# A latent-attention stage: split operands for the weighted sums, four query tiles gathered, normalising on GpSimd, projections issued in halves

## The chip, the core and the metric

The kernel runs on one core of one Trainium2 chip. The core has five engines with a program each: TensorE (PE, with its weight loads listed apart as PEld), VectorE (DVE), ScalarE (ACT), GpSimd (POOL) and SyncE (SP, which issues DMAs). They run their own instructions in order and wait for one another by semaphores. The metric is the device time of one execution in microseconds (us), lower is better.

## The reference, cut to what matters

Two blocks follow one another on a sequence of 1024 rows of width 1024: a gated linear attention layer with a dilated-window attention layer, then a differential attention layer with a multi-head latent attention (MLA) layer. The change touches the MLA layer alone, and in it what stands from the projections of a head to its weighted sum:

```python
q = (_rmsnorm(q_a, q_a_norm_g) @ w_q_b).reshape(b, s, MLA_HEADS, MLA_NOPE + MLA_ROPE)
...
kv = (_rmsnorm(c_kv, kv_a_norm_g) @ w_kv_b).reshape(b, s, MLA_HEADS, MLA_NOPE + MLA_V)
k_nope, v = kv[..., :MLA_NOPE], kv[..., MLA_NOPE:]
...
    sc = (jnp.einsum('bqhd,bkhd->bhqk', qn, k_nope, preferred_element_type=f32)
          + jnp.einsum('bqhr,bkr->bhqk', qp, k_pe, preferred_element_type=f32)) * scale
    p = jax.nn.softmax(sc, axis=-1)
    return jnp.einsum('bhqk,bkhd->bqhd', p.astype(v.dtype), v)
...
o = o.reshape(b, s, MLA_WIDTH) * jax.nn.silu(z)
```

There are 8 heads, 1024 keys and 1024 queries, and 128 value columns in a head. All data is float32.

## The kernel before

The program is a row of phases, each a block in which every engine has its own program, with all engines meeting at the end of a block. `mla_phase` is the last phase but one; behind it stands `out_phase` with number 3. Most products are made from split operands: a float32 tensor `x` is held as `x_hi` (rounded to the type float32r) and `x_lo` (the rest, float32r too), and a product is three matmuls of 512 columns, hi by hi, hi by lo and lo by hi (`project_half`, L132 to L134). The weighted sum of the MLA heads is the exception: it multiplies float32 by float32.

`mla_phase` first rotates the positional part of the queries for all heads (its front, with the buffers `swp` and `q_pe`), and projects the first head. Then it does 8 heads, written for each engine as `head(i, u, last)`, two to a round of a loop and the last two written out. A head works in 8 query tiles `n` of 128 rows:

- TensorE computes `scores(n)` (10 matmuls, L2187 to L2192) into one of two halves of the PSUM tensor `at`, tile after tile by turns.
- VectorE takes the row maximum (L2343) and its negative multiple `nm` (L2345).
- ScalarE takes the exponential into a buffer `p`, with the row sum `den` from the same instruction (L2282).
- VectorE takes the reciprocal `rd` (L2337) and normalises the row tile in place (L2339).
- TensorE turns the tile in 8 transposes, `turn_p(n)` (L2208), into the PSUM bank `g.pj[:, 0, :]`, of which there is one.
- ScalarE copies it to `p_t` (L2293), and `output(n)` multiplies it by `v` in 8 matmuls of 128 columns (L2216) into `out`, which is `g.pj[:, 1, :]`.

The values of a head come as `v_t` with rows and columns exchanged and are turned by `turn_v` (L2198) and copied to `v` by ScalarE (L2286). While a head ends, TensorE projects the next head's queries into the first half of `at` (`project_q`, 18 matmuls), its keys into the second half (`project_k`, 12) and its values into the bank that `turn_p` uses (`project_v`, 12). ScalarE and VectorE split the queries and keys into `q_hi`, `q_lo`, `k_hi`, `k_lo` (`take_q`, `take_kv`, `lower_q`, `lower_k`); VectorE multiplies the head's result by the gate (L2351). GpSimd splits the weights of later heads (`split_slot`, L108 and L110).

Nothing orders the work but the order in which the instructions of an engine are written, and the semaphores: `m.exps` counts exponentials, `m.t_done` turned tiles, `m.pt_evac` tiles taken out of the PSUM bank, `m.p_ready` normalised tiles, `m.pv_done` weighted sums, `m.lo_ready` split keys.

Of the kernel before, what the change touches and what calls it, by code (L numbers as in the profile page):

```python
# [20 lines left out]
F32 = mybir.dt.float32  # L21
F32R = mybir.dt.float32r
I32 = mybir.dt.int32
ALU = mybir.AluOpType
# [3 lines left out]
P = 128  # L28
# [2071 lines left out]
def mla_phase(nc, g):  # L2100
# [5 lines left out]
    with ExitStack() as ctx:  # L2106
        sb = lambda n, shape, dt=F32: ctx.enter_context(nc.sbuf_tensor("mla_" + n, shape, dt))
        q_hi, q_lo, k_hi, k_lo = (g.x_hi[:, j, :] for j in range(4))
        pe_both = g.x_lo
        p, pt = sb("p", [P, 2, S]), sb("p_t", [P, 2, S])  # L2110
        v, v_t = sb("v", [P, NT, P]), sb("v_t", [P, S])
        swp, q_pe = p, pt
        own = (slice(0, MLA_ROPE), slice(MLA_ROPE, P))
        mx, nm, den, rd = sb("max", [P, 2]), sb("neg_max", [P, 2]), sb("den", [P, 2]), sb("rden", [P, 2])
        names = ("swapped cosined turned pe_ready pe_hi_ready hi_ready lo_ready proj_done vt_done vt_copied v_ready s_done nm_ready exps p_ready "
                 "t_done pt_evac pv_done o_taken").split()
        m = semaphores(nc, "mla_", names)
        block = ctx.enter_context(nc.Block())
        at = g.at
# [16 lines left out]
        @block.gpsimd  # L2136
        def _(pool):
            for j in range(PAIRS):
                if j % 2 == 0:
                    split_slot(nc, pool, g, s0 + 2 + j // 2, 0)  # L2140
                pool.wait_ge(m.swapped, j + 1)
                nc.gpsimd.tensor_tensor(swp[:, j % 2, :], swp[:, j % 2, :], g.sin[:, :], ALU.mult).then_inc(m.turned, 1)
            with pool.Fori(0, PAIRS) as i:
                for u in range(2):
                    split_slot(nc, pool, g, s0 + 4 + u, i * 2)

        @block.tensor
        def _(pe):
            def project(bank, u, k_tiles, first_block, signal):
                for half in range(2):  # L2150
                    project_half(nc, g, bank[:, cols[half]], u, half, g.lat_hi, g.lat_lo, k_tiles, first_block, signal=signal if half else None)

            def project_q(u):
                project(q_bank, u, range(N_Q), 0, m.proj_done)

            def project_k(u):
                project(k_bank, u, range(N_Q, N_Q + N_KV), N_Q, m.proj_done)
# [17 lines left out]
            def head(i, u, last):  # L2175
                h = i * 2 + u

                def scores(n):
                    if n == 0:
                        pe.wait_ge(m.lo_ready, h + 1)  # L2180
                    elif n >= 2:
                        pe.wait_ge(m.exps, h * NT + (n - 1))
                    tile = slice(n * P, (n + 1) * P)
                    for half in range(2):
                        c = cols[half]
                        dst = at[:, (n % 2) * S:(n % 2 + 1) * S][:, c]
                        nc.tensor.matmul(dst, q_hi[:, tile], k_hi[:, c], start=True, stop=False)  # L2187
                        nc.tensor.matmul(dst, q_hi[:, tile], k_lo[:, c], start=False, stop=False)
                        nc.tensor.matmul(dst, q_lo[:, tile], k_hi[:, c], start=False, stop=False)
                        q_rot = pe_both[:, h, tile]  # L2190
                        nc.tensor.matmul(dst, q_rot, g.k_pe_hi[:, c], start=False, stop=False)
                        mm = nc.tensor.matmul(dst, q_rot, g.k_pe_lo[:, c], start=False, stop=True)  # L2192
                    mm.then_inc(m.s_done, 1)

                def turn_v():
                    pe.wait_ge(m.vt_copied, h + 1)
                    for t in range(NT):
                        mm = nc.tensor.transpose(v_bank[:, t * P:(t + 1) * P], v_t[:, t * P:(t + 1) * P], g.ident[:, :])  # L2198
                    mm.then_inc(m.vt_done, 1)

                def turn_p(n):
                    pe.wait_ge(m.p_ready, h * NT + (n + 1))
                    if n == 0:
                        pe.wait_ge(m.v_ready, h + 1)
                    else:
                        pe.wait_ge(m.pt_evac, h * NT + n)
                    for t in range(NT):
                        mm = nc.tensor.transpose(g.pj[:, 0, t * P:(t + 1) * P], p[:, n % 2, t * P:(t + 1) * P], g.ident[:, :])  # L2208
# [36 lines left out]
        def _(act):  # L2245
# [27 lines left out]

            def head(i, u, last):
                h = i * 2 + u
                for n in range(NT + 1):
                    if n < NT:
                        b = n % 2
                        if n >= 2:
                            act.wait_ge(m.t_done, h * NT + (n - 1))  # L2280
                        act.wait_ge(m.nm_ready, h * NT + (n + 1))
                        nc.scalar.activation(p[:, b, :], at[:, b * S:(b + 1) * S], ACT.Exp, bias=nm[:, b:b + 1],  # L2282
                                             scale=SCALE, accum_out=den[:, b:b + 1]).then_inc(m.exps, 1)
                        if n == 0:
                            act.wait_ge(m.vt_done, h + 1)
                            nc.scalar.copy(v[:, :, :].rearrange("p t d -> p (t d)"), v_bank).then_inc(m.v_ready, 1)  # L2286
                    elif not last:
                        take_q(h + 1)
                    if n >= 1:
                        act.wait_ge(m.t_done, h * NT + n)  # L2290
                        if n >= 3:
                            act.wait_ge(m.pv_done, h * NT + (n - 2))
                        nc.scalar.copy(pt[:, (n - 1) % 2, :], g.pj[:, 0, :]).then_inc(m.pt_evac, 1)  # L2293
                if not last:
                    take_kv(h + 1)

# [5 lines left out]
        def _(dve):  # L2302
# [27 lines left out]

            def head(i, u, last):
                h = i * 2 + u
                for n in range(NT + 1):
                    if n >= 1:
                        b = (n - 1) % 2
                        dve.wait_ge(m.exps, h * NT + n)
                        nc.vector.reciprocal(rd[:, b:b + 1], den[:, b:b + 1])  # L2337
                        dve.drain()
                        nc.vector.tensor_scalar(p[:, b, :], p[:, b, :], rd[:, b:b + 1], None, ALU.mult).then_inc(m.p_ready, 1)  # L2339
                    if n < NT:  # L2340
                        b = n % 2
                        dve.wait_ge(m.s_done, h * NT + (n + 1))
                        nc.vector.tensor_reduce(mx[:, b:b + 1], at[:, b * S:(b + 1) * S], AX.X, ALU.max)  # L2343
                        dve.drain()
                        nc.vector.tensor_scalar(nm[:, b:b + 1], mx[:, b:b + 1], -SCALE, None, ALU.mult).then_inc(m.nm_ready, 1)  # L2345
                if not last:
                    lower_q(h + 1)
                    lower_k(h + 1)
                dve.wait_ge(m.pv_done, h * NT + NT)
# [200 lines left out]
```

## Time and profile before

| | |
|---|---|
| median of 3 runs | 3019.07 us (3018.03 to 3022.44) |
| the profiled execution, its own time | 3015.28 us |
| its span, from the first to the last instruction | 3013.5 us |
| PE busy over the span | 2809.1 us (93%) |
| DVE, ACT, POOL busy | 1501.9 us (50%), 1185.2 us (39%), 951.4 us (32%) |
| mean granted clock of TensorE | 0.967 of full speed |
| the eight MLA heads, from the first scores to the last gate product | 2493.48 to 2899.61 us of the span |

Busy shares are means over stages that have different limits. What the change is worth has to be read in the stretch of the heads, from which engine waits there and for whom. The granted clock is a share of 2.4 GHz; 0.50 is 1.2 GHz.

### The profile page before, as it was taken

How to read it: one execution, taken by the hardware profiler on the slowest of the kernel's cores; microseconds unless marked ns; L12 is line 12 of the kernel's file. 1: busy time of each engine (PE TensorE's matmuls, PEld its weight loads, DVE VectorE, ACT ScalarE, POOL GpSimd, SP SyncE). 2: the span in 40 equal slices, each digit the busy share in tenths (PEclk: the TensorE clock that was granted, in tenths of full speed). 3: DMA queues.
4: the chain of work that ended last, by engine and by line, in shares of the span. 5: the costliest groups of instructions: out<-in, count | busy, mean ns of one | idle time of the engine just before them, and what ended most of it. 6: DMA issues, size and time to landing. Idle time of an engine off the chain costs nothing. (4 is left out here: it accounts for less than half of the span.)

```text
span 3013.5 us, 38793 instructions
## 1 busy us (share of the span) xinstructions
PE 2809.1 (93%) x14702; PEld 2303.8 (76%) x14702; DVE 1501.9 (50%) x1968; ACT 1185.2 (39%) x1974; POOL 951.4 (32%) x490
## 2 busy tenths in 40 slices
PE   7999997899999999978799999999699979999988
PEld 5887785678888888866577778777486768888876
DVE  6765565704544154456455565566642334444343
ACT  4133222424444244524345545555522334444431
POOL 3553452055344533330333333233021340000020
PEclk9999998999999999988899999999899989999999
DMA  4224323111100100031211111011041110000021
GB/s 155 91 77 132 118 70 118 63 49 36 36 28 29 49 29 28 29 120 42 65 36 43 42 29 43 29 43 35 24 144 36 42 42 15 8 15 8 15 84 56
DMA packets 57305, 162.33 MB, mean 54 GB/s; under 512 B 8400, under 2 KB 10064, under 8 KB 57168
## 3 DMA queue, kind: packets, MB, share of 16 engines
q1 hardware_dynamic: 49968, 134.17, 13.9%
q10 hardware_dynamic: 7200, 26.22, 2.7%
q8 instruction: 99, 1.62, 0.2%
q14 instruction: 38, 0.31, 0.0%
HBM read 133.99 MB, written 17.99 MB: 50 GB/s over the span
## 5 line engine op out<-in xcount | busy, mean ns | idle before, releaser
L108 POOL TENSOR_SCALAR w_hi<-w_raw 128x1024 fp32r<-128x1024 f32 x126 | 138.6, 1100 | 1467.7 <-PE pj L134 525.2
L110 POOL TENSOR_TENSOR w_lo<-w_raw,w_hi 128x1024 fp32r<-128x1024 f32 x126 | 309.9, 2459 | 19.3 <-issue 5.6
L1257 PE MATMUL pj<-x_hi,w_hi 128*128 128x512 f32 x688 | 285.2, 415 | 3.0 <-ACT swa_swapped L1388 3.0
L1259 PE MATMUL pj<-x_hi,w_lo 128*128 128x512 f32 x688 | 269.5, 392 | 0.0
L1258 PE MATMUL pj<-x_lo,w_hi 128*128 128x512 f32 x688 | 269.2, 391 | 0.0
L132 PE MATMUL pj<-x_hi,w_hi 128*128 128x512 f32 x544 | 220.0, 404 | 11.5 <-DVE gate_cumsum L550 7.5
L1704 PE MATMUL pj<-x_hi,w_hi 128*128 128x512 f32 x496 | 216.2, 436 | 7.1 <-ACT da_raw L1819 7.1
L134 PE MATMUL pj<-x_hi,w_lo 128*128 128x512 f32 x544 | 213.7, 393 | 0.0
L133 PE MATMUL pj<-x_lo,w_hi 128*128 128x512 f32 x544 | 213.6, 393 | 0.0
L1706 PE MATMUL pj<-x_hi,w_lo 128*128 128x512 f32 x496 | 195.6, 394 | 0.0
L1705 PE MATMUL pj<-x_lo,w_hi 128*128 128x512 f32 x496 | 195.0, 393 | 0.0
L1935 DVE TENSOR_REDUCE da_neg_max<-at 128x1 f32<-128x1024 f32 x128 | 150.6, 1217 | 85.6 <-PE at L1732 85.4
L782 PE MATMUL pj<-x_hi,out_w_hi 128*128 128x512 f32 x384 | 153.1, 399 | 0.0
L1257 PEld LDWEIGHTS pj<-x_hi,w_hi 128*128 128x128 f32 x688 | 130.5, 190 | 29.0 <-issue 3.6
L1259 PEld LDWEIGHTS pj<-x_hi,w_lo 128*128 128x128 f32 x688 | 129.6, 188 | 28.4
L783 PE MATMUL pj<-x_lo,out_w_hi 128*128 128x512 f32 x384 | 150.3, 391 | 0.0
L784 PE MATMUL pj<-x_hi,out_w_lo 128*128 128x512 f32 x384 | 150.1, 391 | 0.0
L1258 PEld LDWEIGHTS pj<-x_lo,w_hi 128*128 128x128 f32 x688 | 129.9, 189 | 24.7
L782 PE MATMUL pj<-x_hi,w_hi 128*128 128x512 f32 x176 | 87.2, 495 | 61.1 <-DVE x_lo L929 33.6
L1490 DVE TENSOR_TENSOR swa_q<-pj,swa_cos 128x512 f32<-128x512 f32 x60 | 41.3, 689 | 202.0 <-PE pj L1259 201.5
L1841 ACT COPY da_p_t<-pj 128x512 f32<-128x512 f32 x128 | 74.8, 585 | 168.2 <-PE pj L1740 163.9
L862 ACT ACTIVATE out_squares<-o_t 128x512 f32<-128x512 f32 x64 | 40.5, 633 | 253.1 <-DVE o_t L950 119.9
(352 smaller groups left out, 6730.3 us busy)
## 6 DMA issues: line engine op xcount, KB each, us to landing
w_raw<-w_slots SPq DMA_DIRECT2D x158, 512.0 KB, 3.5
o_t<-ada_t ACTq DMA_DIRECT2D x24, 512.0 KB, 3.6
ada_row<-ada_t ACTq DMA_DIRECT2D x24, 512.0 KB, 3.6
x_res<-o_t SPq DMA_DIRECT2D x24, 512.0 KB, 2.7
o_t<-x_res SPq DMA_DIRECT2D x24, 512.0 KB, 6.5
da_swapped<-da_raw SPq DMA_DIRECT2D x64, 128.0 KB, 2.3
o_t<-x_t SPq DMA_DIRECT2D x4, 1024.0 KB, 9.2
o_t<-x_t SPq DMA_DIRECT2D x8, 512.0 KB, 7.4
```

The source lines that it names most:

```text
L110: nc.gpsimd.tensor_tensor(g.w_lo[:, u, :], g.w_raw[:, u, :], g.w_hi[:, u, :], ALU.subtract)\
L132: nc.tensor.matmul(dst, w_hi, x_hi[:, k, cols], start=(j == 0), stop=False)
L133: nc.tensor.matmul(dst, w_hi, x_lo[:, k, cols], start=False, stop=False)
L134: mm = nc.tensor.matmul(dst, w_lo, x_hi[:, k, cols], start=False, stop=(j == n - 1))
L782: nc.tensor.matmul(dst, w_hi[:, w], g.x_hi[:, k, cols[half]], start=(k == 0), stop=False)
L1257: nc.tensor.matmul(proj(half), g.w_hi[:, u, w], g.x_hi[:, k, cols[half]], start=(k == 0), stop=False)
L1258: nc.tensor.matmul(proj(half), g.w_hi[:, u, w], g.x_lo[:, k, cols[half]], start=False, stop=False)
L1259: mm = nc.tensor.matmul(proj(half), g.w_lo[:, u, w], g.x_hi[:, k, cols[half]], start=False, stop=(k == KT - 1))
L1704: nc.tensor.matmul(proj(half), g.w_hi[:, u, w], g.x_hi[:, k, cols[half]], start=(k == 0), stop=False)
L1705: nc.tensor.matmul(proj(half), g.w_hi[:, u, w], g.x_lo[:, k, cols[half]], start=False, stop=False)
L1706: mm = nc.tensor.matmul(proj(half), g.w_lo[:, u, w], g.x_hi[:, k, cols[half]], start=False, stop=(k == KT - 1))
L1935: nc.vector.tensor_reduce(nm[:, col:col + 1], map_banks(c), AX.X, ALU.max, negate=True).then_inc(m.nm_ready, 1)
```

## The change

1. The weighted sum takes split operands. `v` becomes `v_hi` and `v_lo`, the turned tile becomes `pt_hi` and `pt_lo`, each of them gathered over four query tiles (512 columns). `output(half)` does 24 matmuls of 512 columns once per four tiles, where `output(n)` did 8 float32 matmuls of 128 columns for every tile.
2. ScalarE's copy of the turned tile writes `pt_hi` (`take_p`), and VectorE then subtracts it from the PSUM bank into `pt_lo` (`lower_p`). The bank is free for the next `turn_p` when VectorE has subtracted. VectorE makes `v_lo` in the same way.
3. The normalising product moves from VectorE to GpSimd (`normalize`); GpSimd's split of a weight slot stands behind the third tile of a head.
4. The orders change: ScalarE takes the high part of tile n - 2 ahead of the exponential of tile n, TensorE turns tile n - 2 behind `scores(n)` (before: tile n - 1), and the next head's query and key projections are issued in halves of 512 columns around the last two turns.
5. The front has buffers of its own, the exponentials go to the memory of the rotation tables, the high parts to the unused half of `x_hi`.

```diff
-        p, pt = sb("p", [P, 2, S]), sb("p_t", [P, 2, S])
-        v, v_t = sb("v", [P, NT, P]), sb("v_t", [P, S])
-        swp, q_pe = p, pt
+        with ExitStack() as front:
+            swp, q_pe = (front.enter_context(nc.sbuf_tensor("mla_front_" + n, [P, 2, S], F32)) for n in ("swapped", "q_pe"))
+        v_t, v_hi, v_lo = sb("v_t", [P, S]), sb("v_hi", [P, NT, P], F32R), sb("v_lo", [P, NT, P], F32R)
+        pt_hi, pt_lo = g.x_hi[:, 4:8, :].rearrange("p a (b q) -> p (a b) q", q=HALF), sb("p_t_lo", [P, NT, HALF], F32R)
+        p = (g.cos, g.sin)
...
+            def normalize(h, n):
+
+                b = n % 2
+                pool.wait_ge(m.rd_ready, h * NT + (n + 1))
+                nc.gpsimd.tensor_scalar(p[b][:, :], p[b][:, :], rd[:, b:b + 1], 0.0, ALU.mult, ALU.add).then_inc(m.p_ready, 1)
+
+            for h in range(MLA_HEADS):
+                for n in range(NT):
+                    normalize(h, n)
+                    if n == 2:
+                        split_slot(nc, pool, g, s0 + 4 + h % 2, h - h % 2)
...
-                def output(n):
-                    pe.wait_ge(m.pt_evac, h * NT + (n + 1))
-                    if n == 0:
+                def output(half):
+
+                    pe.wait_ge(m.pt_evac, h * NT + (4 * half + 4))
+                    if half == 0:
                         pe.wait_ge(m.o_taken, h + 1)
+                    dst = out[:, cols[half]]
                     for t in range(NT):
-                        mm = nc.tensor.matmul(out[:, n * P:(n + 1) * P], v[:, t, :], pt[:, n % 2, t * P:(t + 1) * P],
-                                              start=(t == 0), stop=(t == NT - 1))
+                        nc.tensor.matmul(dst, v_hi[:, t, :], pt_hi[:, t, :], start=(t == 0), stop=False)
+                        nc.tensor.matmul(dst, v_hi[:, t, :], pt_lo[:, t, :], start=False, stop=False)
+                        mm = nc.tensor.matmul(dst, v_lo[:, t, :], pt_hi[:, t, :], start=False, stop=(t == NT - 1))
                     mm.then_inc(m.pv_done, 1)
...
                 scores(1)
-                turn_p(0)
                 for n in range(2, NT):
                     scores(n)
-                    output(n - 2)
-                    turn_p(n - 1)
+                    if n == 6:
+                        output(0)
+                    turn_p(n - 2)
                 if not last:
                     pe.wait_ge(g.w_ready, h + (s0 + 4))
                     pe.wait_ge(m.exps, h * NT + (NT - 1))
-                    project_q(1 - u)
-                output(NT - 2)
+                    project_q(1 - u, (0,))
+                turn_p(NT - 2)
+                if not last:
+                    project_q(1 - u, (1,))
+                    pe.wait_ge(m.exps, h * NT + NT)
+                    project_k(1 - u, (0,))
                 turn_p(NT - 1)
                 if not last:
-                    pe.wait_ge(m.exps, h * NT + NT)
-                    project_k(1 - u)
-                output(NT - 1)
+                    project_k(1 - u, (1,))
+                output(1)
...
+                def take_p(n):
+
+                    act.wait_ge(m.t_done, h * NT + (n + 1))
+                    if n % 4 == 0:
+                        act.wait_ge(m.pv_done, h * 2 + n // 4)
+                    nc.scalar.copy(pt_hi[:, :, (n % 4) * P:(n % 4 + 1) * P], g.pj[:, 0, :].rearrange("p (t q) -> p t q", q=P)).then_inc(m.pt_high, 1)
...
+                    dve.wait_ge(m.pt_high, h * NT + (n + 1))
+                    own_cols = slice((n % 4) * P, (n % 4 + 1) * P)
+                    nc.vector.tensor_tensor(pt_lo[:, :, own_cols], g.pj[:, 0, :].rearrange("p (t q) -> p t q", q=P),
+                                            pt_hi[:, :, own_cols], ALU.subtract).then_inc(m.pt_evac, 1)
...
+                    elif n == NT and not last:
+                        lower_q(h + 1)
+                    if n >= 2:
+                        lower_p(n - 2)
                 if not last:
-                    lower_q(h + 1)
                     lower_k(h + 1)
```

The order of the instructions shows in three places. The first is VectorE from the first reciprocal of a head to the end of its second or third maximum. Before, with `mla_max` the maximum, `mla_neg_max` its multiple and `mla_rden` the reciprocal:

```order
L2337 RECIPROCAL mla_rden<-mla_den 128x1
L2339 TENSOR_SCALAR mla_p<-mla_p,mla_rden 128x1024
L2342 REGISTER_ALU
L2343 TENSOR_REDUCE mla_max<-at 128x1
L2345 TENSOR_SCALAR mla_neg_max<-mla_max 128x1
```

In the changed kernel the same place reads so (`mla_p_t_lo` is `pt_lo`, and `x_hi` behind `pj` is `pt_hi`):

```order
L2367 RECIPROCAL mla_rden<-mla_den 128x1
L2369 REGISTER_ALU
L2370 TENSOR_TENSOR mla_v_lo<-pj,mla_v_hi 128x1024
L2374 REGISTER_ALU
L2375 TENSOR_REDUCE mla_max<-at 128x1
L2377 TENSOR_SCALAR mla_neg_max<-mla_max 128x1
L2367 RECIPROCAL mla_rden<-mla_den 128x1
L2374 REGISTER_ALU
L2375 TENSOR_REDUCE mla_max<-at 128x1
L2377 TENSOR_SCALAR mla_neg_max<-mla_max 128x1
L2360 TENSOR_TENSOR mla_p_t_lo<-pj,x_hi 128x8x128
```

The normalising product is gone, the low part of the values stands ahead of the second maximum, and the low part of tile 0 behind the third.

The second place is VectorE at the end of a head. Before (`x_hi` behind `at` is the split of the next head's queries and then keys, `o_t` the gate product):

```order
L2337 RECIPROCAL mla_rden<-mla_den 128x1
L2339 TENSOR_SCALAR mla_p<-mla_p,mla_rden 128x1024
L2324 ISA
L2325 TENSOR_TENSOR x_hi<-at,x_hi 128x1024
L2328 REGISTER_ALU
L2329 TENSOR_TENSOR x_hi<-at,x_hi 128x1024
L2351 ISA
L2351 TENSOR_TENSOR o_t<-o_t,pj 128x1024
```

In the changed kernel:

```order
L2360 TENSOR_TENSOR mla_p_t_lo<-pj,x_hi 128x8x128
L2367 RECIPROCAL mla_rden<-mla_den 128x1
L2347 ISA
L2348 TENSOR_TENSOR x_hi<-at,x_hi 128x1024
L2360 TENSOR_TENSOR mla_p_t_lo<-pj,x_hi 128x8x128 x2
L2351 REGISTER_ALU
L2352 TENSOR_TENSOR x_hi<-at,x_hi 128x1024
```

The low parts of tiles 6 and 7 stand behind the split of the next head's queries (L2348) and ahead of that of its keys (L2352).

The third place is ScalarE in the middle of a head. Before (`mla_p_t` is the turned tile):

```order
L2281 REGISTER_ALU
L2282 ACTIVATE mla_p,mla_den<-at,mla_neg_max 128x1024
L2293 COPY mla_p_t<-pj 128x1024
L2281 REGISTER_ALU
L2282 ACTIVATE mla_p,mla_den<-at,mla_neg_max 128x1024
```

In the changed kernel (`rope_cos` and `rope_sin` are the two buffers of the exponentials):

```order
L2309 REGISTER_ALU
L2310 ACTIVATE rope_sin,mla_den<-at,mla_neg_max 128x1024
L2299 REGISTER_ALU
L2300 CAST x_hi<-pj 128x8x128
L2309 REGISTER_ALU
L2310 ACTIVATE rope_cos,mla_den<-at,mla_neg_max 128x1024
```

The copy behind an exponential was that of the tile one earlier; now the cast between two exponentials is that of tile n - 2, ahead of the exponential of tile n.

## Rows read from the trace of the kernel before

**Rows 1.** The page, part 1: busy time, share of the span, instructions.

```profile
PE 2809.1 (93%) x14702; PEld 2303.8 (76%) x14702; DVE 1501.9 (50%) x1968; ACT 1185.2 (39%) x1974; POOL 951.4 (32%) x490
```

**Rows 2.** Busy time by engine in one head; then PEclk, DMA share, GB/s.

```profile
2597.50:2648.80 51.30, 50.57 (x324) 44.85 (x323) 21.76 (x35) 21.42 (x28) 3.42 (x2) 1.00 0.04 11
```

**Rows 3.** TensorE's waits over the eight heads (total us, times, longest).

```profile
PE pj L2208 <- DVE mla_p L2339: 4.8, 8, 0.6
PE pj L2216 <- ACT mla_p_t L2293: 2.2, 2, 1.1
```

**Rows 4.** Timeline of TensorE in that head: start, duration, then the instruction.

```profile
2597.53 0.39 PE L2187 MATMUL at<-x_hi 128*128 128x512 f32 x1
...
2599.80 1.04 PE L2198 MATMUL pj<-ident,mla_v_t 128*128 128x128 f32 x8
...
2603.78 1.09 PE L2208 MATMUL pj<-ident,mla_p 128*128 128x128 f32 x8 [0.62 <-DVE mla_p L2339]
2604.63 0.47 PE L2187 MATMUL at<-x_hi 128*128 128x512 f32 x1
...
2607.29 2.05 PE L2216 MATMUL pj<-mla_p_t,mla_v 128*128 128x128 f32 x16
2609.18 1.04 PE L2208 MATMUL pj<-ident,mla_p 128*128 128x128 f32 x8
2609.97 0.48 PE L2187 MATMUL at<-x_hi 128*128 128x512 f32 x1
...
2612.34 1.95 PE L2216 MATMUL pj<-mla_p_t,mla_v 128*128 128x128 f32 x16
2614.12 1.04 PE L2208 MATMUL pj<-ident,mla_p 128*128 128x128 f32 x8
...
2648.76 0.39 PE L2187 MATMUL at<-x_hi 128*128 128x512 f32 x1
```

**Rows 5.** Timeline of ScalarE in that head.

```profile
2601.50 1.12 ACT L2282 ACTIVATE mla_p<-at,mla_neg_max 128x1024 f32<-128x1024 f32 x1 [2.75 <-DVE mla_neg_max L2345]
...
2606.23 1.01 ACT L2293 COPY mla_p_t<-pj 128x1024 f32<-128x1024 f32 x1
```

**Rows 6.** Timeline of VectorE, the end of the head before and that head.

```profile
2594.26 1.22 DVE L2329 TENSOR_TENSOR x_hi<-at,x_hi 128x1024 fp32r<-128x1024 f32 x1 [4.17 <-ACT x_hi L2270]
...
2600.01 1.23 DVE L2343 TENSOR_REDUCE mla_max<-at 128x1 f32<-128x1024 f32 x1 [3.40 <-PE at L2192]
2601.31 0.15 DVE L2345 TENSOR_SCALAR mla_neg_max<-mla_max 128x1 f32<-128x1 f32 x1
2602.73 0.16 DVE L2337 RECIPROCAL mla_rden<-mla_den 128x1 f32<-128x1 f32 x1 [1.27 <-ACT mla_p L2282]
2602.97 0.75 DVE L2339 TENSOR_SCALAR mla_p<-mla_p,mla_rden 128x1024 f32<-128x1024 f32 x1
```

**Rows 7.** ScalarE's copies by line L470: minimum, median, maximum ns.

```profile
L470 ACT COPY gla_v<-at x8: 991/1004/1020, 96.2 to 426.5; 128x1024 f32<-128x1024 f32 x8
```

**Rows 8.** GpSimd's groups over the heads: busy us, mean ns of one.

```profile
L110 POOL TENSOR_TENSOR w_lo<-w_raw,w_hi 128x1024 fp32r<-128x1024 f32 x8 | 19.0, 2373 | 1.2 <-issue 1.1
L108 POOL TENSOR_SCALAR w_hi<-w_raw 128x1024 fp32r<-128x1024 f32 x8 | 8.5, 1062 | 344.3 <-PE pj L134 344.3
```

**Rows 9.** Timeline of TensorE behind a wait, at the first head's start.

```profile
2493.48 0.50 PE L2187 MATMUL at<-x_hi 128*128 128x512 f32 x1 [2.89 <-DVE x_hi L2329]
...
2494.69 0.63 PE L2192 MATMUL at<-mla_k_pe_lo,x_lo 128*128 128x512 f32 x1
...
2498.26 0.47 PE L2187 MATMUL at<-x_hi 128*128 128x512 f32 x1
```

**Rows 10.** TensorE's busy time and granted clock, stretches of another phase with waits.

```profile
2115.00:2120.00 5.00, 3.38 (x26) 1.00 0.00 0
2135.00:2140.00 5.00, 2.44 (x19) 0.93 0.02 3
2140.00:2145.00 5.00, 5.00 (x30) 0.73 0.00 0
```

More of the change, by code:

```diff
@@ L2109, in mla_phase @@
         pe_both = g.x_lo
-        p, pt = sb("p", [P, 2, S]), sb("p_t", [P, 2, S])
-        v, v_t = sb("v", [P, NT, P]), sb("v_t", [P, S])
-        swp, q_pe = p, pt
+        with ExitStack() as front:
[3 more added lines that the diff above has]
+        p = (g.cos, g.sin)
         own = (slice(0, MLA_ROPE), slice(MLA_ROPE, P))
         mx, nm, den, rd = sb("max", [P, 2]), sb("neg_max", [P, 2]), sb("den", [P, 2]), sb("rden", [P, 2])
-        names = ("swapped cosined turned pe_ready pe_hi_ready hi_ready lo_ready proj_done vt_done vt_copied v_ready s_done nm_ready exps p_ready "
-                 "t_done pt_evac pv_done o_taken").split()
+        names = ("swapped cosined turned pe_ready pe_hi_ready hi_ready lo_ready proj_done vt_done vt_copied vh_ready v_ready s_done nm_ready exps rd_ready p_ready "
+                 "t_done pt_high pt_evac pv_done o_taken").split()
         m = semaphores(nc, "mla_", names)
@@ L2142, in _, with project, project_q, project_k @@
                 nc.gpsimd.tensor_tensor(swp[:, j % 2, :], swp[:, j % 2, :], g.sin[:, :], ALU.mult).then_inc(m.turned, 1)
-            with pool.Fori(0, PAIRS) as i:
-                for u in range(2):
-                    split_slot(nc, pool, g, s0 + 4 + u, i * 2)
+            def normalize(h, n):
[7 more added lines that the diff above has]
+                        split_slot(nc, pool, g, s0 + 4 + h % 2, h - h % 2)
         @block.tensor
         def _(pe):
-            def project(bank, u, k_tiles, first_block, signal):
-                for half in range(2):
+            def project(bank, u, k_tiles, first_block, signal, halves=(0, 1)):
+                for half in halves:
                     project_half(nc, g, bank[:, cols[half]], u, half, g.lat_hi, g.lat_lo, k_tiles, first_block, signal=signal if half else None)
[L2153 to L2157, printed above, removed]
+            def project_q(u, halves=(0, 1)):
+                project(q_bank, u, range(N_Q), 0, m.proj_done, halves)
+            def project_k(u, halves=(0, 1)):
+                project(k_bank, u, range(N_Q, N_Q + N_KV), N_Q, m.proj_done, halves)
             def project_v(u):
@@ L2207, in turn_p @@
                     for t in range(NT):
-                        mm = nc.tensor.transpose(g.pj[:, 0, t * P:(t + 1) * P], p[:, n % 2, t * P:(t + 1) * P], g.ident[:, :])
+                        mm = nc.tensor.transpose(g.pj[:, 0, t * P:(t + 1) * P], p[n % 2][:, t * P:(t + 1) * P], g.ident[:, :])
                     mm.then_inc(m.t_done, 1)
-                def output(n):
-                    pe.wait_ge(m.pt_evac, h * NT + (n + 1))
-                    if n == 0:
+                def output(half):
+                    pe.wait_ge(m.pt_evac, h * NT + (4 * half + 4))
+                    if half == 0:
                         pe.wait_ge(m.o_taken, h + 1)
+                    dst = out[:, cols[half]]
                     for t in range(NT):
-                        mm = nc.tensor.matmul(out[:, n * P:(n + 1) * P], v[:, t, :], pt[:, n % 2, t * P:(t + 1) * P],
-                                              start=(t == 0), stop=(t == NT - 1))
+                        nc.tensor.matmul(dst, v_hi[:, t, :], pt_hi[:, t, :], start=(t == 0), stop=False)
+                        nc.tensor.matmul(dst, v_hi[:, t, :], pt_lo[:, t, :], start=False, stop=False)
+                        mm = nc.tensor.matmul(dst, v_lo[:, t, :], pt_hi[:, t, :], start=False, stop=(t == NT - 1))
                     mm.then_inc(m.pv_done, 1)
@@ L2275, in head @@
                 h = i * 2 + u
-                for n in range(NT + 1):
+                def take_p(n):
[3 more added lines that the diff above has]
+                    nc.scalar.copy(pt_hi[:, :, (n % 4) * P:(n % 4 + 1) * P], g.pj[:, 0, :].rearrange("p (t q) -> p t q", q=P)).then_inc(m.pt_high, 1)
+                for n in range(NT + 2):
+                    if n >= 2:
+                        take_p(n - 2)
                     if n < NT:
@@ L2285, in head @@
                             act.wait_ge(m.vt_done, h + 1)
-                            nc.scalar.copy(v[:, :, :].rearrange("p t d -> p (t d)"), v_bank).then_inc(m.v_ready, 1)
-                    elif not last:
+                            nc.scalar.copy(v_hi[:, :, :].rearrange("p t d -> p (t d)"), v_bank).then_inc(m.vh_ready, 1)
+                    elif n == NT and not last:
                         take_q(h + 1)
[L2289 to L2293, printed above, removed]
                 if not last:
@@ L2332, in head, with lower_p @@
                 h = i * 2 + u
-                for n in range(NT + 1):
-                    if n >= 1:
+                def lower_p(n):
+                    dve.wait_ge(m.pt_high, h * NT + (n + 1))
+                    own_cols = slice((n % 4) * P, (n % 4 + 1) * P)
+                    nc.vector.tensor_tensor(pt_lo[:, :, own_cols], g.pj[:, 0, :].rearrange("p (t q) -> p t q", q=P),
+                                            pt_hi[:, :, own_cols], ALU.subtract).then_inc(m.pt_evac, 1)
+                for n in range(NT + 2):
+                    if 1 <= n <= NT:
                         b = (n - 1) % 2
                         dve.wait_ge(m.exps, h * NT + n)
-                        nc.vector.reciprocal(rd[:, b:b + 1], den[:, b:b + 1])
-                        dve.drain()
-                        nc.vector.tensor_scalar(p[:, b, :], p[:, b, :], rd[:, b:b + 1], None, ALU.mult).then_inc(m.p_ready, 1)
+                        nc.vector.reciprocal(rd[:, b:b + 1], den[:, b:b + 1]).then_inc(m.rd_ready, 1)
+                        if n == 1:
+                            dve.wait_ge(m.vh_ready, h + 1)
+                            nc.vector.tensor_tensor(v_lo[:, :, :].rearrange("p t d -> p (t d)"), v_bank,
+                                                    v_hi[:, :, :].rearrange("p t d -> p (t d)"), ALU.subtract).then_inc(m.v_ready, 1)
                     if n < NT:
@@ L2345, in head @@
                         nc.vector.tensor_scalar(nm[:, b:b + 1], mx[:, b:b + 1], -SCALE, None, ALU.mult).then_inc(m.nm_ready, 1)
+                    elif n == NT and not last:
+                        lower_q(h + 1)
+                    if n >= 2:
+                        lower_p(n - 2)
                 if not last:
-                    lower_q(h + 1)
                     lower_k(h + 1)
-                dve.wait_ge(m.pv_done, h * NT + NT)
+                dve.wait_ge(m.pv_done, h * 2 + 2)
                 o_h = g.o_t[:, bass.ds(h, 1), :].rearrange("p o s -> p (o s)")
```

2 lines of the change are left out of this document (1 added, 1 removed).

## The prediction

> **What bounds the kernel now.** I read the page's busy shares first: TensorE is busy 93% of the span, VectorE half of it [rows 1]. That is a mean over all phases, so I then read the busy times of one MLA head. There TensorE works 50.57 of 51.30 us at the full clock, VectorE 21.76, ScalarE 21.42 and GpSimd 3.42 [rows 2]. The waits agree: over all eight heads TensorE waits 0.6 us once per head for the first normalised tile and 1.1 us twice in the last head [rows 3]. So TensorE bounds this stage, and an edit pays here only if it shortens TensorE's own work and nothing comes to wait instead. The third view is the timeline, from which the price of each step comes.
>
> TensorE [rows 4]: a head takes 2648.76 - 2597.53 = 51.23 us. Ten matmuls of 512 columns take 2599.80 - 2597.53 = 2.27, so 0.227 each. Eight transposes take 0.79 to the next start (2609.18 to 2609.97) and 1.04 to their end; ten matmuls behind them take 2.37, so the change of kind costs 0.09. A float32 weighted sum of one tile takes 2614.12 - 2612.34 = 1.78. Behind a wait a group starts colder: transposes take 0.85 and end after 1.09, a weighted sum takes 1.89.
>
> The others: an exponential has its row sum out 1.23 after its start (2601.50 to the reciprocal at 2602.73), a ScalarE copy from PSUM takes 1.01 [rows 5, 6]. On VectorE the maximum and its multiple take 1.45 together (2600.01 to 2601.46), a subtraction of an SBUF operand from PSUM 1.22, a reciprocal 0.16 [rows 6]. A semaphore costs 0.04 to 0.06 (maximum's multiple ready at 2601.46, exponential at 2601.50 [rows 5, 6]); I take 0.05.
>
> **The weighted sums: what is removed.** Eight times 1.78 = 14.24 us per head go, and 48 matmuls of 512 columns come: 48 x 0.227 = 10.89. TensorE saves 3.35 us per head, 26.8 in all. Its own work in a head is then 8 x 2.27 for the scores, 9 x (0.79 + 0.09) for turning values and tiles, 42 x 0.227 = 9.53 for the projections and 10.89: 46.5 us. My way of adding gives 51.17 for the head before (14.24 in place of 10.89, plus 1.34 of waits and cold starts), against 51.23 measured.
>
> **The PSUM bank: what is added.** There is one bank for turned tiles. Before, it was free after ScalarE's copy, and a float32 weighted sum stood in between as cover. Now it is free only after VectorE's subtraction too. From one turn to the next at the earliest: 1.09 to the end of the transposes, 0.05, copy 1.01, 0.05, subtraction 1.22, 0.05 = 3.47 us. What TensorE has to do meanwhile is a turn and one set of scores: 0.85 + 0.09 + 2.27 = 3.21. The copy in runs of 128 columns is no dearer: line L470 writes eight such runs in 1.00 [rows 7]. For a subtraction in such runs no row shows a price; bounds are 0.75, the product with both ends in SBUF, and the 1.22 with an unbroken row [rows 6]. I take 1.22, since the operands come from PSUM and SBUF as there.
>
> **One head, walked through** (times from its first scores; each wait is TensorE's):
> - The maximum starts at 2.48, the exponential of tile 0 at 3.98, and ends at 5.18. ScalarE copies the high part of the values 5.08 to 6.09, VectorE the low part 6.14 to 7.36, and only then comes the second maximum; the exponential of tile 1 runs 8.78 to 9.98. Scores 3, which need that half of `at`, could start at 8.56 and start at 10.03: 1.47.
> - VectorE goes on with the reciprocal and the maximum of tile 2 (10.19 to 11.64) and subtracts tile 0 until 12.86. Turn 1 could start at 12.40, starts at 12.91: 0.51.
> - Turns 2, 3 and 5 and the first weighted sum each wait 3.47 - 3.21 = 0.26: 1.05.
> - Between turns 5 and 6 stands half a query projection, 0.94 + 9 x 0.227 = 2.98 against 3.47: 0.49.
> - So turn 1 at 12.91 is followed by turns 2 and 3 at 16.38 and 19.85, the weighted sum at 23.32 (24 x 0.227 and 0.1 cold: 5.54), turn 4 at 28.86, scores 7 at 29.74, turns 5 and 6 at 32.28 and 35.75. Behind turn 6 TensorE has the other half of the queries (to 38.74) and half of the keys (to 40.10). But VectorE's queue has the split of the next queries ahead of the subtraction of tile 6. ScalarE copies those queries 38.95 to 39.96, VectorE splits them 40.01 to 41.23 and subtracts tile 6 until 42.37. Turn 7 starts at 42.42: 2.32. Behind it stand half of the keys, the second weighted sum and the values, and for those the whole next head.
> - Turn 7 ends at 43.51, is copied to 44.57, subtracted to 45.84; half of the keys hid 1.36 of that, and the weighted sum starts at 45.89: 1.17. Weighted sum 5.5, values 2.7: the next head starts at 54.15.
>
> The waits come to 7.0 us and the cold starts behind them (three groups at 0.10, six turns at 0.06) to 0.66, where before both were 1.34. Per head: -3.35 + 7.0 + 0.66 - 1.34 = +2.98. Seven heads: +20.9. The last head has no projections to put between turns 5, 6, 7 and the sum, so each waits 3.47 - 0.94 = 2.53; by the same adding it takes 49.7 where 45.8 stood: +3.9. Together +24.8.
>
> **Edits costed at nothing.** VectorE loses the product of 0.75 per tile and gains the subtraction; its cost lies in the loop above. GpSimd's normalising has one tensor operand: bounds 1.06 (a product with a constant) and 2.37 (two tensor operands) [rows 8]. I take 1.06 by the operand count. It is hidden: tile 2 is normalised 13.15 to 14.2, the weight split behind it takes 1.06 + 2.37 and some 0.3 of gaps, tile 3 is ready at 18.95 and turned at 19.85. The cover is gone from about 1.5 on. The front's buffers and the memory of the exponentials move no instruction.
>
> **The clock.** Waits have a second price. At the first head's start TensorE waits 2.89, then matmuls last 0.63 instead of 0.39, and scores and value turns take 2498.26 - 2493.48 = 4.78 where the later head took 3.07 (2597.53 to 2600.60, which is 2599.80 + 0.80) [rows 4, 9]: 1.7 us. In another phase a stretch with 2.44 of 5 us busy ends at 0.93 of the clock and the next has 0.73, while one with 3.38 busy keeps 1.00 [rows 10]. At 40.1 to 45.9 the changed head has 2.3 of 5.8 us busy, nearer to the first; the last head's end likewise. Bounds are nothing and all eight heads, 13.6 us; I take three in eight, since the two pieces of idling are parted by 2.3 us of work: +5. In the Trainium skill, TensorE: Matmul & The Clock Gate (A second HAM failure mode: psum-queue depth-cycling) says that short idling between groups while PSUM banks are cycled makes the clock swing between its levels. By that rule all eight heads would pay and the sum would be 24.8 + 13.6, 3057; of the two stretches of that other phase one went so and one did not [rows 10].
>
> **Sum.** 24.8 + 5 = +30 on the profiled execution: its span 3013.5 with 1.8 around it is 3015.3, so 3045. The median of the runs lies 3.8 higher, so **3049 us** is forecast. Own range: no clock loss and semaphores at 0.04 (-2) give 3040; all heads 3057.
>
> **Rivals.**
> - *The clock falls more than once a head*: 16 x 1.7 = 27 in place of 5: 3071. For it speaks that nine waits stand in each head; against, that eight of them are under 1.5 us, and that the stretch with 3.38 of 5 us busy kept the clock [rows 10].
> - *Normalising at two-operand speed*: at 2.4, tile 2 is ready at 15.55, the split ends at 19.25, tile 3 at 21.65, turn 3 comes 1.85 late in every head: +15, 3064. It decides from 1.5 us on. For it: the factor is read from memory, which no GpSimd row shows; against: one tensor operand [rows 8].
> - *Faster: the subtraction runs at 0.75*. The loop of 3.47 falls to 3.00, under 3.21; the loop's waits vanish, those around turn 7 shrink by 1.4 and those around the second and third tile by about 1.3, so a head takes 50.3 and the last one also shrinks: about -7 in all, 3012. It decides below 0.9. Against it: the 1.22 with a PSUM operand [rows 6].
> - *The change brings what TensorE saves*: all waits hidden, -27, 2992. The queue order at turn 7 alone speaks against it.
> - *No change*: waits of 4.3 per head instead of 7.0, such as when turn 7 did not wait for the split of the queries (-2.3 per head): 3025 with the last head's share, and within 6 us with a little more.
>
> **Chances.** Forecast 0.62; clock heavier 0.10; normalising slow 0.10; faster by either way 0.10; no change 0.08. A measurement of this kernel can tell about 0.2%, 6 us, from none. Faster 0.10, same 0.08, slower 0.82. The range for 8 in 10 reaches from 3026, under the forecast's lower end towards the last rival, to 3068, into the two slower ones.
>
> **What the changed profile would show.** Right: a head near 54 us; TensorE waiting 2.3 us once per head for VectorE's low part of tile 6, 1.2 for that of tile 7, and 1.5 for the second exponential; VectorE's subtractions at 1.22, GpSimd's normalising near 1.06; the float32 sums replaced by groups of 24 at 0.227. Wrong: subtractions under 0.9, normalising over 1.5 with TensorE waiting for GpSimd, or a clock under 1.00 through most of the heads.

## The result, and the profile of the changed kernel

The changed kernel takes 3052.84 us (median of 4 runs, 3052.41 to 3062.7) against 3019.61 (4 runs, 3018.03 to 3022.44). The ratio is 1.0115, with a 95% interval of 1.0097 to 1.0133: slower by 33 us, where 3049 and a range of 3026 to 3068 had been forecast.

The page, part 1, of the changed kernel answers to [rows 1]:

```profile
PE 2805.1 (92%) x14062; PEld 2264.6 (74%) x14062; DVE 1532.0 (50%) x1976; ACT 1183.2 (39%) x1974; POOL 1023.0 (34%) x554
```

TensorE is busy 4 us less in a span that is 38 us longer. Over the stage of the eight heads alone (columns as in [rows 2]: stretch, length, then PE, PEld, DVE, ACT, POOL, granted clock, DMA share, GB/s; first before, then changed) it is busy 7 us less:

```profile
2493.40:2899.70 406.30, 396.96 (x2534) 351.89 (x2534) 171.75 (x279) 167.68 (x221) 25.02 (x15) 1.00 0.04 11
2500.70:2939.20 438.50, 389.82 (x1894) 309.57 (x1894) 205.34 (x286) 165.70 (x221) 99.15 (x80) 0.97 0.03 10
```

That is far less than the 26.8 us of work that the change saves. Ahead of a wait the last matmul counts to its end, 0.39 us, where the next one would have started 0.227 behind it [rows 4], behind a wait a group starts slower, and some matmuls ran at the lower clock. With the waits gone the saving shows almost whole (the version with all three edits, below). The busy times of one head and of the last head, in the same columns:

```profile
2614.60:2669.10 54.50, 48.78 (x243) 38.78 (x242) 26.01 (x36) 21.09 (x28) 12.39 (x10) 1.00 0.03 10
2887.60:2939.20 51.60, 41.09 (x191) 32.25 (x189) 23.54 (x34) 18.05 (x25) 12.38 (x10) 0.87 0.03 11
```

A head took 51.3 us with 50.6 busy [rows 2]; it now takes 54.5 with 48.8 busy: 1.8 us less work, 5.0 us more idling. TensorE's waits from the first rotation to the end of the heads, which answer to [rows 3]:

```profile
PE pj L2219 <- DVE mla_p_t_lo L2360: 28.7, 41, 2.5
PE at L132 <- DVE mla_front_q_pe L2339: 10.3, 1, 10.3
PE at L2198 <- ACT rope_sin L2310: 9.7, 8, 1.2
PE pj L2229 <- DVE mla_p_t_lo L2360: 7.5, 7, 2.4
PE at L2198 <- DVE x_hi L2352: 3.0, 1, 3.0
```

The second and fifth rows stand ahead of the heads and were there before at 10.3 and 2.9. The other three are new, 46 us in eight heads: the next turn (L2219) and the weighted sum (L2229) wait for VectorE's low part of the turned tile, and scores 3 wait for the second exponential. None of the rows names GpSimd. Where it is worst, at the end of a head, TensorE's timeline reads so:

```profile
2648.39 1.06 PE L2219 MATMUL pj<-ident,rope_cos 128*128 128x128 f32 x8 [0.38 <-DVE mla_p_t_lo L2360]
...
2655.12 1.06 PE L2219 MATMUL pj<-ident,rope_sin 128*128 128x128 f32 x8 [2.23 <-DVE mla_p_t_lo L2360]
...
2658.55 0.50 PE L2229 MATMUL pj<-x_hi,mla_v_hi 128*128 128x512 f32 x1 [0.97 <-DVE mla_p_t_lo L2360]
```

VectorE in the same stretch:

```profile
2652.62 1.23 DVE L2348 TENSOR_TENSOR x_hi<-at,x_hi 128x1024 fp32r<-128x1024 f32 x1 [4.30 <-ACT x_hi L2283]
2653.76 1.22 DVE L2360 TENSOR_TENSOR mla_p_t_lo<-pj,x_hi 128x1024 fp32r<-128x1024 f32 x1
2657.27 1.22 DVE L2360 TENSOR_TENSOR mla_p_t_lo<-pj,x_hi 128x1024 fp32r<-128x1024 f32 x1 [2.30 <-ACT x_hi L2300]
```

The high part of tile 6 was copied by ScalarE from 2649.49 to 2650.51. VectorE sits idle for 4.30 us all the same, because the split of the next head's queries (L2348) stands ahead in its queue and its input is not there. Only behind it comes the subtraction that frees the bank, until 2654.98, and turn 7 starts at 2655.12.

What the new instructions cost (groups over the heads; busy us, mean ns, idle before):

```profile
L2360 DVE TENSOR_TENSOR mla_p_t_lo<-pj,x_hi 128x1024 fp32r<-128x1024 f32 x64 | 78.2, 1223 | 99.9 <-ACT x_hi L2300 99.6 <-issue 0.3
...
L2300 ACT CAST x_hi<-pj 128x1024 fp32r<-128x1024 f32 x64 | 64.9, 1014 | 141.2 <-PE pj L2219 141.2
...
L2150 POOL TENSOR_SCALAR rope_sin<-rope_sin,mla_rden 128x1024 f32<-128x1024 f32 x32 | 36.0, 1126 | 69.2 <-DVE mla_rden L2367 67.5 <-issue 1.8
```

From the turn of one head's values to that of the next, heads take 54.3 to 54.5 us, two of them 55.5 and 55.2; before it was 51.25. The last one, from there to the end of the gate product, takes 51.5 (2887.62 to 2939.16), before 43.5. Seven heads give +24.1, the last +8.0, the first scores +0.2: the stage is 32.3 us longer. This execution also reached the heads 7.3 us later (2500.73 against 2493.48, [rows 9]) through phases in which both kernels issue the same instructions, and its last phase was 1.9 shorter; runs of the kernel before spread over 12 us themselves (3014.36 to 3026.55 in 21 runs), so this part is put down to the execution, not to the change. That is not shown in full: the nine traces of the changed kernel and its versions reached the heads between 2498.09 and 2513.26, and the one trace of the kernel before, at 2493.48, is of an execution 4 us under its median. The medians differ by 33.2 and the stage by 32.3, so little of the loss can lie outside the heads.

### The profile page after: what moved, and what is told of

Read it like the earlier page. It is cut to its first block and busy times, and to the rows that moved or that the text cites. A ratio compares the mean times of both kernels' runs of the same rounds, so it can differ in the third digit from the quotient of the medians.

```text
span 3051.2 us, 37477 instructions
## 1 busy us (share of the span) xinstructions
PE 2805.1 (92%) x14062; PEld 2264.6 (74%) x14062; DVE 1532.0 (50%) x1976; ACT 1183.2 (39%) x1974; POOL 1023.0 (34%) x554
## 5 line engine op out<-in xcount | busy, mean ns | idle before, releaser
L782 PE MATMUL pj<-x_hi,out_w_hi 128*128 128x512 f32 x384 | 153.2, 399 | 0.0
L782 PE MATMUL pj<-x_hi,w_hi 128*128 128x512 f32 x176 | 87.8, 499 | 62.1 <-DVE x_lo L929 34.3
```

What stands on the lines that cost most here:

```text
L782: nc.tensor.matmul(dst, w_hi[:, w], g.x_hi[:, k, cols[half]], start=(k == 0), stop=False)
```

## The experiments

All kernels are the changed one with the edit shown; the diffs are cut to what matters, with the cuts marked by `...`. Ratios are to the kernel before on the same chip. In the expectations theory Q says that the loss is TensorE waiting for VectorE's subtractions, each at the price of its place in the queue and of the one PSUM bank; rivals are named there.

**The subtraction of tile 6 ahead of the split of the queries.**

```diff
-                    elif n == NT and not last:
-                        lower_q(h + 1)
                     if n >= 2:
                         lower_p(n - 2)
+                    if n == NT and not last:
+                        lower_q(h + 1)
```

> VectorE's subtraction of tile 6 is put ahead of the split of the next head's queries. Theory Q (queue and bank: TensorE waits for VectorE's subtractions, each at the price of its place in the queue): the wait of 2.2 us before turn 7 goes, nothing else moves, a head falls from 54.45 to about 52.1, the last head stays; seven heads, -16, so 3037 us. Rival G (the product on GpSimd is what comes late): no change, 3053. Rival C (the lost clock is the main loss): the two heads that fell to half clock recover, -2, 3051.

Measured: 3033.04 us (ratio 1.0047, 1.0031 to 1.0064). VectorE at the end of a head:

```profile
2696.78 1.23 DVE L2360 TENSOR_TENSOR mla_p_t_lo<-pj,x_hi 128x1024 fp32r<-128x1024 f32 x1 [2.23 <-ACT x_hi L2300]
2698.86 1.22 DVE L2348 TENSOR_TENSOR x_hi<-at,x_hi 128x1024 fp32r<-128x1024 f32 x1 [0.85 <-ACT x_hi L2283]
2701.10 1.22 DVE L2360 TENSOR_TENSOR mla_p_t_lo<-pj,x_hi 128x1024 fp32r<-128x1024 f32 x1 [1.02 <-ACT x_hi L2300]
```

The subtraction no longer stands behind the split, and heads take 51.9 to 52.3, as expected. The exchanged order gives back 20 us of 33: some 17 from the wait (seven heads, 2.4 each), and with it went the clock loss in all heads but the last, which also takes 1.4 less; so the total is 4 under the 3037 expected. This is the largest single wait, and rival G (GpSimd), which expected no change, has nothing to say of it.

**The low part of the values behind the second maximum.**

```diff
-                        if n == 1:
-                            dve.wait_ge(m.vh_ready, h + 1)
-                            nc.vector.tensor_tensor(v_lo[:, :, :].rearrange("p t d -> p (t d)"), v_bank,
-                                                    v_hi[:, :, :].rearrange("p t d -> p (t d)"), ALU.subtract).then_inc(m.v_ready, 1)
...
                         nc.vector.tensor_scalar(nm[:, b:b + 1], mx[:, b:b + 1], -SCALE, None, ALU.mult).then_inc(m.nm_ready, 1)
+                        if n == 1:
+                            dve.wait_ge(m.vh_ready, h + 1)
+                            nc.vector.tensor_tensor(v_lo[:, :, :].rearrange("p t d -> p (t d)"), v_bank,
+                                                    v_hi[:, :, :].rearrange("p t d -> p (t d)"), ALU.subtract).then_inc(m.v_ready, 1)
```

> VectorE makes the low part of the values behind the second maximum of a head instead of ahead of it. Theory Q: the wait of 1.2 us for the second exponential becomes about 0.2, the first turn comes 0.2 to 0.7 later, net -1.05 per head, -8, so 3044 us. Rivals G and C: no change, 3053 within 3.

Measured: 3050.14 us (3042.94 to 3058.39; ratio 1.0095, 1.0073 to 1.0117), so by the times alone inconclusive. In its trace the wait for the second exponential is gone, and the first turn waits up to 0.56 for the low part of the values instead:

```profile
PE pj L2219 <- DVE mla_v_lo L2376: 4.2, 8, 0.6
```

Heads that keep the clock take 53.5 to 53.6, 0.9 less than 54.45, nearly the 1.05 expected. But four heads lost some clock where two had, and this execution reached the heads at 2513.26, 12.5 us later than the changed kernel's, in phases that the edit does not touch. From the first turn of values to the last gate product the stage is 7.0 us shorter than in the changed kernel (427.45 against 434.45), where 8 were expected. The step is right by its stretch; its total can't be read from these runs.

**Without the subtraction.**

```diff
-                        nc.tensor.matmul(dst, v_hi[:, t, :], pt_lo[:, t, :], start=False, stop=False)
+                        nc.tensor.matmul(dst, v_hi[:, t, :], pt_hi[:, t, :], start=False, stop=False)
...
-                    nc.scalar.copy(pt_hi[:, :, (n % 4) * P:(n % 4 + 1) * P], g.pj[:, 0, :].rearrange("p (t q) -> p t q", q=P)).then_inc(m.pt_high, 1)
+                    nc.scalar.copy(pt_hi[:, :, (n % 4) * P:(n % 4 + 1) * P], g.pj[:, 0, :].rearrange("p (t q) -> p t q", q=P)).then_inc(m.pt_evac, 1)
...
-                    if n >= 2:
-                        lower_p(n - 2)
```

> VectorE's subtraction of the turned tile is left out, so the low part of the softmax weights is left out of the sum; the matmul that read it reads the high part a second time, so that TensorE has the same work, and the PSUM bank is free after ScalarE's copy. Theory Q: a head falls to 48.6, the last one from 51.5 to 44.9, -47 in all, 3006 us, below the kernel before. Rival G: the product on GpSimd stays, so most of the loss stays, 3045 or more. Rival C: the loss is idling, so it falls too, but only by as much as the waits for VectorE are idle time; Q and C differ in the granted clock, which C wants to explain most of the 33 us, where Q gives it 6.

Measured: 3003.94 us (ratio 0.9954, 0.9940 to 0.9967); heads take 48.7, the last one 45.2 (2843.57 to 2888.77). TensorE's waits in it, from the first scores to a little beyond the heads (L782 belongs to the next phase):

```profile
PE at L2198 <- ACT rope_sin L2310: 9.7, 8, 1.2
PE pj L782 <- DVE x_lo L929: 5.8, 3, 3.5
PE pj L2219 <- POOL rope_sin L2150: 3.2, 9, 1.4
PE pj L2219 <- ACT x_hi L2300: 1.2, 1, 1.2
PE pj L2229 <- ACT x_hi L2300: 1.1, 1, 1.1
```

With GpSimd's product and all matmuls in place, 49 us come back, of the 33 that were lost and the 27 that TensorE saves. What GpSimd itself holds up is 3.2 us in eight heads. Rival G falls. This edit takes VectorE's work and the longer hold of the bank away at once; the two edits of the order and the halves below take them apart.

**The product back on VectorE.**

```diff
...
-                        nc.vector.reciprocal(rd[:, b:b + 1], den[:, b:b + 1]).then_inc(m.rd_ready, 1)
+                        nc.vector.reciprocal(rd[:, b:b + 1], den[:, b:b + 1])
+                        dve.drain()
+                        nc.vector.tensor_scalar(p[b][:, :], p[b][:, :], rd[:, b:b + 1], None, ALU.mult).then_inc(m.p_ready, 1)
```

On GpSimd the calls of `normalize` go (not shown), and it keeps the split of the weights.

> The normalising product goes back from GpSimd to VectorE, between the reciprocal and the next maximum. Theory Q: VectorE's queue is what TensorE waits for, 0.75 us more per tile in it makes a head 1.3 us longer, +10, 3063 us. Rival G: the late hand-over to GpSimd is gone, the loss shrinks, 3035 or less.

Measured: 3063.47 us (ratio 1.0145, 1.0125 to 1.0164), heads that keep the clock take 55.5 to 55.6, 1.05 more than with GpSimd (1.3 expected). That part of the change helps, by 7 us in the stretch of the heads and 10 by the medians: VectorE's queue is what counts, and GpSimd takes load from it.

**The PSUM bank in halves.**

```diff
-                    for t in range(NT):
-                        mm = nc.tensor.transpose(g.pj[:, 0, t * P:(t + 1) * P], p[n % 2][:, t * P:(t + 1) * P], g.ident[:, :])
-                    mm.then_inc(m.t_done, 1)
+                    for half in range(2):
+                        if n > 0:
+                            pe.wait_ge(m.pt_evac, (h * NT + n) * 2 - 1 + half)
+                        for t in range(half * 4, half * 4 + 4):
+                            mm = nc.tensor.transpose(g.pj[:, 0, t * P:(t + 1) * P], p[n % 2][:, t * P:(t + 1) * P], g.ident[:, :])
+                        mm.then_inc(m.t_done, 1)
...
+                    for half in range(2):
+                        act.wait_ge(m.t_done, (h * NT + n) * 2 + 1 + half)
+                        nc.scalar.copy(pt_hi[:, 4 * half:4 * half + 4, (n % 4) * P:(n % 4 + 1) * P],
+                                       g.pj[:, 0, cols[half]].rearrange("p (t q) -> p t q", q=P)).then_inc(m.pt_high, 1)
...
+                    for half in range(2):
+                        dve.wait_ge(m.pt_high, (h * NT + n) * 2 + 1 + half)
+                        own = slice(4 * half, 4 * half + 4)
+                        nc.vector.tensor_tensor(pt_lo[:, own, own_cols], g.pj[:, 0, cols[half]].rearrange("p (t q) -> p t q", q=P),
+                                                pt_hi[:, own, own_cols], ALU.subtract).then_inc(m.pt_evac, 1)
```

Where `output` and ScalarE wait for whole tiles, their counts double (not shown).

> The PSUM bank of the turned tile is handed on in two halves: four transposes, a ScalarE copy and a VectorE subtraction of 512 columns each, so that the first half is free earlier. A ScalarE copy of 512 columns takes 0.585 us in the profile of before, a VectorE operation from PSUM 0.689. Theory Q: from one turn to the next at the earliest falls from 3.47 to about 2.8 us, under TensorE's 3.21; the four waits of 0.2 go, the wait before turn 7 stays at about 1.8 and that before the second weighted sum falls to about 0.5; a head takes 51.2, the last about 46, -31 in all: 3022 us, level with the kernel before. Rival S (more instructions and semaphores eat the gain, 16 more on ScalarE and VectorE in each head): 3045 or more.

Measured: 3019.01 us (ratio 0.9996, 0.9987 to 1.0005), level with before; heads take 51.0, the last one 42.9 where 46 were expected. Of the turns' waits for the subtraction nine are left, one of 1.7 in each of seven heads before turn 7 and two in the last head, and one wait of the weighted sum there:

```profile
PE pj L2220 <- DVE mla_p_t_lo L2365: 14.2, 9, 1.7
PE pj L2230 <- DVE mla_p_t_lo L2365: 1.5, 1, 1.5
```

The short ones between turns are gone, and no head loses clock. Of the three edits this one alone gives back the most, 34 us. Rival S, that twice the instructions eat the gain, falls.

**Both orders together, without the halves** (the first two diffs).

> The two changes of VectorE's order together, without the halves. Theory Q: the gains add, 54.45 - 2.4 - 1.0 = 51.0 per head, the last head 50.5 with its slow clock, 3026 us. Rival: the two waits are one behind the other and the gains don't add, 3033 as for the first alone.

Measured: 3025.96 us (ratio 1.0023, 1.0013 to 1.0032), heads 51.0 to 51.2, the last one 49.2. The two gains add: 54.45 less 2.4 and 0.9 is 51.15.

**All three** (the first two diffs and that of the halves).

> The halves, the subtraction of tile 6 ahead of the split of the queries, and the low part of the values behind the second maximum, together. Theory Q: a head takes 47.9, the last about 44 to 45, 2996 us, 0.8% below the kernel before. Rival S: 3025 or more.

Measured: 2993.74 us (2991.4 to 2996.43; ratio 0.9913, 0.9900 to 0.9927): faster than both kernels, and 59 us under the changed one. Heads take 47.9 to 48.0, the last one 41.6 (2837.89 to 2879.50), some 3 less than expected. The whole stage and one head of it:

```profile
2498.20:2879.60 381.40, 370.68 (x1894) 307.06 (x1894) 214.62 (x351) 172.58 (x285) 99.36 (x80) 1.00 0.04 12
2646.00:2694.00 48.00, 47.28 (x244) 39.27 (x243) 27.19 (x44) 21.92 (x36) 12.42 (x10) 1.00 0.03 12
```

TensorE's waits, from the first scores to a little beyond the heads:

```profile
PE pj L782 <- DVE x_lo L929: 5.7, 3, 3.5
PE pj L2220 <- DVE mla_v_lo L2381: 4.3, 8, 0.6
PE pj L2230 <- DVE mla_p_t_lo L2365: 2.6, 8, 1.5
PE pj L2220 <- DVE mla_p_t_lo L2365: 2.3, 2, 1.4
```

TensorE is busy 47.3 of 48.0 us, nearly all of a head again, with 3.3 us less to do; over the stage it is busy 26.3 us less than before (370.68 against 396.96), where 26.8 were worked out. That leaves little room for a cause that was not named.

**Work in the waits.** Half of the key projection is done twice ahead of turn 7, and three groups of ten matmuls that nobody reads stand in the last head's waits:

```diff
+                def idle_work():
+                    for half in range(2):
+                        for j in range(5):
+                            nc.tensor.matmul(at[:, cols[half]], q_hi[:, 0:P], k_hi[:, cols[half]], start=(j == 0), stop=(j == 4))
...
                     pe.wait_ge(m.exps, h * NT + NT)
                     project_k(1 - u, (0,))
+                    project_k(1 - u, (0,))
+                else:
+                    idle_work()
```

> The changed kernel with matmuls whose results nobody reads put into TensorE's waits: half of the key projection a second time before turn 7, and ten matmuls each before turn 6, turn 7 and the second sum of the last head. Theory Q gives the lost clock 6 us: the heads keep the full clock, every head takes 54.45, the last one 47.5 to 48 instead of 51.5, so 3047 us. Rival: the slow matmuls have another cause than the idling, or the waits do not hide the added work: 3053 or more.

Measured: 3045.31 us (3043.15 to 3048.07; ratio 1.0086, 1.0071 to 1.0101): with more matmuls the kernel is 7.5 us faster by the medians and 5.5 in the stretch of the heads. Heads take 54.3 to 54.8 with no matmul at the lower clock, the last one 47.5 (2883.46 to 2931.00). The granted clock in the last head of this kernel, to be read beside the 0.87 of the changed one above:

```profile
2883.40:2931.10 47.70, 44.09 (x221) 34.51 (x219) 23.57 (x34) 18.05 (x25) 12.38 (x10) 1.00 0.03 11
```

So the lost clock is a consequence of the waits, since the clock stays at 1.00 when they are filled, and costs about 5.5 us in the heads: 1.5 in seven heads and 4.0 in the last. The some 27 that remain of the 33 are the waits, less what TensorE saves. As the main cause, rival C falls.

## Why the prediction was right, step by step

**TensorE's saving: right.** Groups of 24 at 0.227 replaced the float32 sums; it shows once nothing waits, in the version with all three edits (47.96 per head against 51.25, 3.3 less; 3.35 was worked out).

**The loop through the bank: right.** Turns follow one another 3.52 us apart (2625.25, 2628.77, 2632.30 in one head; 3.47 forecast), subtractions take 1.22 in runs of 128 columns as without. The profile shows 0.15 to 0.4 of wait where 0.26 to 0.5 were forecast, since it counts from the modelled end of a matmul, which lies 0.16 behind the point from which the working counted.

**Turn 7 and the second sum: right.** 2.23 and 0.97 us were measured, 2.32 and 1.17 forecast; the first experiment shows that the place in VectorE's queue makes the first of them.

**The second exponential: right.** Scores 3 start 9.99 us behind the head's first scores (2622.36 against 2612.37), 10.03 forecast. The profile shows a wait of 1.20 where 1.47 was forecast, again because it counts from the end of the group before, here 0.25 later.

**GpSimd: right.** 1.12 us for a product whose factor is read from memory, 1.06 forecast; the two-operand rival is out.

**A head: 54.45 against 54.15 forecast**, without clock loss; +22.3 instead of +20.9 in seven heads. **The last head** is 8.0 longer; without its lost clock, 4.0 by the experiment that fills the waits, that is +4.0, and +3.9 was forecast.

**The clock: right in kind, its places mis-sized.** Three of eight were taken at 1.7 each, +5. The trace has two of the seven, at 0.7 and 0.8 (the first head is 0.3 longer besides, with the filled waits too), and the last at about 4 (stretches with columns as in [rows 10]):

```profile
2705.00:2710.00 5.00, 2.77 (x14) 0.94 0.00 0
2710.00:2715.00 5.00, 4.72 (x18) 0.71 0.00 0
...
2920.00:2925.00 5.00, 1.94 (x8) 0.61 0.00 0
2925.00:2930.00 5.00, 2.03 (x9) 0.50 0.01 3
2930.00:2935.00 5.00, 5.00 (x13) 0.53 0.00 0
```

In the middle heads the slow matmuls partly fell into a wait that was there anyway (the one before the second sum, 0.97 elsewhere, is 0.28 in one of them and gone in the other), so that they cost less than the price from the first head. In the last head the slow transposes stood in the loop itself, twice, and ten matmuls of the sum ran at 1.2 GHz:

```profile
2921.21 1.94 PE L2219 MATMUL pj<-ident,rope_cos 128*128 128x128 f32 x8 [2.45 <-DVE mla_p_t_lo L2360]
2925.61 1.94 PE L2219 MATMUL pj<-ident,rope_sin 128*128 128x128 f32 x8 [2.45 <-DVE mla_p_t_lo L2360]
2929.91 0.79 PE L2229 MATMUL pj<-x_hi,mla_v_hi 128*128 128x512 f32 x1 [2.36 <-DVE mla_p_t_lo L2360]
```

By the rule of the Trainium skill (TensorE: Matmul & The Clock Gate, A second HAM failure mode: psum-queue depth-cycling), as the prediction reads it, every head would have paid; here three of eight did, so the trace agrees with the kind and not with each occurrence. Which heads pay is not explained: with the values' low part moved, five of eight paid, with tile 6 ahead, only the last. Together the clock cost 5.5 us instead of 5. That the sums are so close is in part luck: the count of three was an estimate without a rule behind it, two of the three cost half of the price and one more than twice as much.

**The sum.** The forecast was 3.8 us low, less than the kernels' own spread. One slip: no clock loss (-5) and cheaper semaphores (-2) give 3042 as the lower end of the prediction's own range, not 3040; nothing hangs on it. The last rival priced a turn 7 that did not wait for the split at 3025; measured with that edit it was 3033.

## What to carry to other kernels

When a buffer's release moves from one engine to the next one down the line, add up the new round trip and compare it with what the producer has to do in the meantime: here 3.47 against 3.21 us, and releasing it by halves cured it. Then read the queue of the engine that now releases: an instruction that waits for something late, put ahead of the release, cost 20 of the 33 us here, and exchanging the two gave them back. The 26.8 us saved on the bounding engine came to nothing until its waits were covered.

## What the runs showed of the hardware that was not expected

Matmuls that nobody reads made the stage of the heads 5.5 us shorter (7.5 by the medians), because TensorE kept the 2.4 GHz level through its waits. And executions of phases that an edit does not touch differ by as much as 15 us here (the heads were reached at 2498.09, 2500.73 and 2513.26 us in three versions of the changed kernel whose programs are the same up to the heads' stage), so that effects under some 10 us had to be read from the stretch of the heads and not from the total.
